# Projection and experts in one block without the barrier between them, and two row tiles of expert 0 multiplied while the routing is finished

## The chip, the cores and the metric

The kernel runs on one core of one Trainium2 chip. The metric is the device time of one execution in microseconds, as the median of three runs. The core has five engines with an instruction stream each: PE multiplies matrices, DVE and ACT work on vectors, POOL (GpSimd) issues the indirect DMAs, SP (SyncE) issues the plain ones.

## The reference, cut to what matters

2,048 prompt and 32 sample tokens of width 1,024 go through one layer: a mixer with an output projection, a layer norm, and a two-level mixture of experts whose result is added and normalised again.

```python
x = layer_norm(ALPHA * x + m, ln1_g, ln1_b)
x = layer_norm(ALPHA * x + hier_moe(x, w_router_group, w_router_expert, moe_w1, moe_w3, moe_w2),
               ln2_g, ln2_b)
# in hier_moe:
g_idx = jnp.argmax(p_grp, axis=-1)                  # one of 4 groups
top_v, top_i = lax.top_k(e_logits, TOP_K_INNER)     # 2 of its 4 experts
h = jax.nn.silu(jnp.einsum('nd,edf->nef', xt, moe_w1)) * jnp.einsum('nd,edf->nef', xt, moe_w3)
h = h * gates.astype(h.dtype)[..., None]
y = jnp.einsum('nef,efd->nd', h, moe_w2)
```

## The kernel before

Every matmul is made of three: each operand is split into a part that PE takes exactly (`hi`, a copy by ACT) and the rest (`lo`, a subtraction by DVE), and hi·hi, hi·lo and lo·hi are summed. There are 17 token tiles of 128 rows (the last has 32) and 16 experts.

**Two blocks.** The first block holds the mixer and, in `mix_project_phase`, the projection: for each token tile t PE multiplies (`project`), DVE adds and normalises, PE turns the normalised rows (`turn`) and multiplies them with the router weights (`route`, `scores`), and DVE copies the logits out (`logits_out`). The tiles go to the router in nine groups (`GROUPED`: seven pairs, then tile 14, then tiles 15 and 16; the last group is `LAST`, number 8). For each group DVE picks the experts (`assign`), PE counts (`counts`), DVE gives every row its slot (`places`), and POOL scatters rows into `xs_scr` and weights into `g_scr` (`scatter`), sorted by expert. The scatters of the last two groups stand in the second block. Between the blocks all five engines meet at a barrier; the second block is `moe_phase`.

**The gap.** After the barrier DVE does `assign` and `places` of the last group and `plan_steps`, which works out which expert and which rows each step takes. PE multiplies DVE's columns into a row, DVE copies it as `plan`. Slots 0 to 127 of expert 0 are filled from groups 0 to 6 or left zero (`reserve`), so that step 0's rows don't depend on the last groups; PE multiplies this tile in three parts (`first_part`) while the plan is made, the third one after DVE's `lo13`, the lo part of expert 0's first weights `w13`.

**Steps.** Then come 41 steps of 128 rows. In step s PE does `output(s-1)`, turns the hidden values of s (`ps_ht`), turns the rows of s+2 and multiplies `hidden(s+1)`. DVE does `h_lo(s-1)`, `x_lo(s+1)`, half of the next expert's `lo13` where this step is the first of an expert, the gated product `hid` of s, the other half, `evict(s-1)` and `lo2`. ACT does `h_hi`, `x_hi(s+1)`, `residual`, both halves of `hi13` and then the silu of s. At its end a step of DVE carries a piece of planning for the final gather: `ranks` in step 0, `slots` in step 2, `records` in step 3, `needed` in step 4. `later_experts` stands ahead of step 0. `then` makes DVE's sequencer wait for each of these small operations, so that the next step's plan entries are read only after the last of them.

SP loads rows (`load`), weights (`next_weights`) and gates (`load_gate`) in the order of the steps, one queue behind the other.

## Time and profile before

| | |
|---|---|
| time before, median of 3 runs | 1213.25 us (1211.74 to 1216.63) |
| span of the profiled execution | 1221.8 us |
| PE busy | 1127.9 us (92%) |
| DVE busy | 808.8 us (66%) |
| ACT busy | 538.7 us (44%) |
| mean granted PE clock | 0.969 |

The profile is of one execution; for it only the span from the first to the last instruction is given, no time beside it. The span is 8.5 us (0.7%) above the median of the runs, so a saving in microseconds is carried from the one to the other as it stands. PEclk is the granted clock of PE as a share of full speed: 1.00 is 2.4 GHz and 0.50 is 1.2 GHz. The barrier stands at 747 to 750 us, the first step at 773 us, the last output near 1187 us.

### The profile page before, as it was taken

The numbers are of one execution on the slowest core, as the hardware profiler recorded it, in microseconds if no ns is written. First come the engines' busy times: TensorE is split into PE (matmuls) and PEld (weight loads), VectorE is DVE, ScalarE is ACT, GpSimd is POOL, SyncE is SP. The second block draws the span as 40 slices with busy tenths as digits, with TensorE's granted clock in tenths as the row PEclk, the third lists the DMA queues.
The fourth block names the chain that finished last, engine by engine and source line by source line (L and its number), as shares of the span: only waits on it lengthen the run. The fifth ranks groups of instructions, "written<-read, shape, count | busy, mean of one in ns | idle before, by whom it ended". The sixth has DMA issues, their size and how long they took to land. (4 is left out here: it accounts for less than half of the span.)

```text
span 1221.8 us, 20871 instructions
## 1 busy us (share of the span) xinstructions
PE 1127.9 (92%) x5734; PEld 998.6 (82%) x5735; DVE 808.8 (66%) x1530; ACT 538.7 (44%) x703; POOL 188.0 (15%) x189
## 2 busy tenths in 40 slices
PE   6999999999999999999999985899998999999970
PEld 6999999999999999788888864677887887777750
DVE  5666455464346556667777766866755798888884
ACT  4465344443344444323222224444544676656530
POOL 1000000000001001002223313315001033221322
PEclk9999999999999999999999997899998999999995
DMA  5331597768776444524444228676766789788563
GB/s 184 124 105 57 134 138 131 76 155 98 92 83 217 189 159 152 197 69 139 149 161 172 105 63 273 234 267 208 265 230 245 271 309 356 292 294 294 192 223 137
DMA packets 86989, 221.08 MB, mean 181 GB/s; under 512 B 18992, under 2 KB 45648, under 8 KB 80656
## 3 DMA queue, kind: packets, MB, share of 16 engines
q1 hardware_dynamic: 57824, 129.90, 32.3%
q0 software_dynamic: 18160, 59.53, 14.6%
q10 hardware_dynamic: 10944, 30.95, 13.5%
q8 instruction: 26, 0.43, 0.1%
q14 instruction: 35, 0.29, 0.1%
HBM read 133.75 MB, written 86.58 MB: 180 GB/s over the span
## 5 line engine op out<-in xcount | busy, mean ns | idle before, releaser
L1462 PE MATMUL ps_h<-x_hi,xt_hi 128*128 x320 | 128.6, 402 | 2.7 <-issue 1.8
L1462 PE MATMUL ps_h<-x_hi,xt_lo 128*128 x320 | 125.0, 391 | 0.0
L1462 PE MATMUL ps_h<-w_lo,xt_hi 128*128 x320 | 124.9, 390 | 0.0
L287 PE MATMUL ps_vb_c<-x_hi,w_hi 128*128 (+1 forms) x320 | 114.6, 358 | 10.6 <-DVE x_lo L461 10.6
L287 PE MATMUL ps_vb_c<-x_hi,w_lo 128*128 (+1 forms) x320 | 113.9, 356 | 0.0
L287 PE MATMUL ps_vb_c<-x_lo,w_hi 128*128 (+1 forms) x320 | 113.2, 354 | 0.0
L287 PE MATMUL ps_va_b<-x_hi,w_lo 128*128 (+1 forms) x320 | 112.7, 352 | 0.0
L287 PE MATMUL ps_va_b<-x_hi,w_hi 128*128 (+1 forms) x320 | 112.6, 352 | 0.0
L287 PE MATMUL ps_va_b<-x_lo,w_hi 128*128 (+1 forms) x320 | 111.8, 349 | 0.0
L1119 DVE TENSOR_TENSOR w_lo<-x_hi_p,x_hi 128x2048 f32 (+1 forms) x32 | 73.1, 2286 | 7.3 <-ACT x_hi L1114 5.6
L476 DVE SCALAR_TENSOR_TENSOR xc<-vb,par,xc 128x416 f32<-128x416 f32 (+1 forms) x60 | 39.1, 652 | 56.1 <-ACT xc L348 52.3
L1462 PEld LDWEIGHTS ps_h<-x_hi,xt_hi 128*128 128x128 f32 x320 | 60.1, 188 | 18.8 <-issue 7.1
L1610 DVE TENSOR_TENSOR w_lo_p<-ps_o,w_hi_p 128x512 f32<-128x512 f32 x82 | 52.7, 685 | 28.4 <-PE ps_o L1442 26.7
L287 PEld LDWEIGHTS ps_vb_c<-x_hi,w_hi 128*128 128x128 f32 x320 | 61.1, 191 | 11.8 <-issue 8.8
L1462 PEld LDWEIGHTS ps_h<-x_hi,xt_lo 128*128 128x128 f32 x320 | 60.1, 188 | 12.6
L1462 PEld LDWEIGHTS ps_h<-w_lo,xt_hi 128*128 128x128 f32 x320 | 60.1, 188 | 11.6
L995 ACT ACTIVATE x_lo<-ps_r_i 128x1024 fp32r<-128x1024 f32 x17 | 17.5, 1027 | 113.0 <-PE ps_r_i L922 113.0
L1442 PE MATMUL ps_o<-w_hi,ht_hi 128*128 x164 | 52.7, 403 | 10.2 <-DVE ht_lo L1590 6.2
L287 PEld LDWEIGHTS ps_vb_c<-x_hi,w_lo 128*128 128x128 f32 x320 | 61.1, 191 | 0.9
L287 PEld LDWEIGHTS ps_vb_c<-x_lo,w_hi 128*128 128x128 f32 x320 | 61.1, 191 | 0.8
L1114 ACT ACTIVATE x_hi<-x_hi_p 128x2048 f32 (+1 forms) x32 | 59.3, 1905 | 4.1 <-PEq L801 4.1
L287 PEld LDWEIGHTS ps_va_b<-x_hi,w_lo 128*128 128x128 f32 x320 | 60.1, 188 | 0.8
(356 smaller groups left out, 2656.1 us busy)
## 6 DMA issues: line engine op xcount, KB each, us to landing
x_hi_p<-in_w SPq DMA_DIRECT2D x48, 1024.0 KB, 5.1
o_scr<-x_raw ACTq DMA_DIRECT2D x42, 512.0 KB
w_lo_p<-xs_scr SPq DMA_DIRECT2D x41, 512.0 KB
...
```

The lines of the kernel that those rows point to most:

```text
L287: mm = pe.matmul(ps[i][:, 0:CHUNK], w[:, i, k], x[:, k, bass.ds(c * CHUNK, CHUNK)], start=(k == 0 and n == 0), stop=(k == KT - 1 and n == 2))
L476: dve.scalar_tensor_tensor(out=xc[:, 0:n], in0=vb[:, k:k + n], scalar=col(CB0 + k), in1=xc[:, 0:n], op0=ALU.mult, op1=ALU.add).then_inc(s_ ...
L995: act.activation(x1_hi[par], ps_t, ACT.Copy).then_inc(s_x1t, 1)
L1114: act.activation(self.half(self.w13_hi, at, i), self.raw_half(i), ACT.Copy).then_inc(self.s_13hi, 1)
L1119: eng.tensor_tensor(self.half(self.w13_lo, at, i), self.raw_half(i), self.half(self.w13_hi, at, i).bitcast(F32), ALU.subtract).then_inc(se ...
L1442: mm = pe.matmul(ps_o[f][:], x[:, k], w[:, bass.ds(at, 1), k, f * 512:f * 512 + 512].rearrange("p o n -> p (o n)"), start=(k == 0 and n == ...
L1462: mm = pe.matmul(ps_h[par][:], x[:, par, k], w[:, bass.ds(at, 1), k].rearrange("p o n -> p (o n)"), start=(k == 0 and n == 0), stop=(k == ...
L1610: ins = dve.tensor_tensor(out[:, par, c], ps_o[f][:], flat(xr[:, slot(par, h), c]), ALU.add)
```

## The change

The barrier and the second block's opening go: each engine's projection code is called at the head of its expert code in one block. What the barrier guarded is guarded by waits on single semaphores (`handover`). Semaphores live to the end of the program. Two tiles of expert 0 instead of one are fixed ahead of the last groups (`FROZEN = 2`). PE turns tile 0 of expert 0 ahead of the last token tile and tile 1 behind it, and multiplies five of the six first parts around the counting. SP loads both row tiles ahead of the weights. ACT and DVE split these tiles between operations of the projection. `later_experts`, with part of the counting that `ranks` did, moves from the gap into step 1, `ranks` from step 0 to step 2, `slots` to step 3, `records` to step 4. Step 0 loses `hidden(1)`, since it is already done. The mixer zero-fills one more row tile.

```diff
+FROZEN = 2
...
-FILLS = 2 + 2 * NE + STEPS - STORED
+FILLS = 2 * FROZEN + 2 * NE + STEPS - STORED
...
         act.wait_ge(s_zero, 1)
-        act.dma_start(xs_scr[P:2 * P, :], zero).then_inc(s_zo, 16)
-        act.dma_start(g_scr[P:2 * P, :], zero[:, 0:1]).then_inc(s_zo, 16)
+        for i in range(1, 1 + FROZEN):
+            act.dma_start(xs_scr[i * P:(i + 1) * P, :], zero).then_inc(s_zo, 16)
+            act.dma_start(g_scr[i * P:(i + 1) * P, :], zero[:, 0:1]).then_inc(s_zo, 16)
...
-        dve.memset(self.start[:, 0:1], float(P))
-        self.then(dve, dve.tensor_scalar(self.run[:, 0:1], self.run[:, 0:1], float(P), None, ALU.max))
+        dve.memset(self.start[:, 0:1], float(FROZEN * P))
+        self.then(dve, dve.tensor_scalar(self.run[:, 0:1], self.run[:, 0:1], float(FROZEN * P), None, ALU.max))
...
-                                    self.wts[0:rows, t, c:c + 1], None).then_inc(self.s_gs, 16)
+                                    self.wts[0:rows, t, c:c + 1], None).then_inc(self.s_gs if n < len(GROUPED) - 2 else self.s_gl, 16)
...
-        block = ctx.enter_context(nc.Block())
...
-
-            sp.wait_ge(s_m, NT)
-            for half in (0, 1):
-                sp.dma_start(ew.raw_half(half), w13[0][:, half * (KT // 2):(half + 1) * (KT // 2)]).then_inc(ew.s_r13[half], 16)
-            sp.dma_start(ew.w2_raw[:], w2[0]).then_inc(ew.s_r2, 16)
-            sp.dma_start(ew.ln2[:], ln[:, 2:4]).then_inc(ew.s_ln2, 16)
-            sp.wait_ge(mx.s_st_out, 16)
-            for n in range(LAST - 5, LAST - 1):
-                sp.wait_ge(rt.s_sc[n % 4], rt.landed(n))
-            sp.wait_ge(rt.s_gs, 16 * TOPK * GROUPED[LAST - 1][0])
...
             scores(NT - 2)
+            ahead()
             turn(NT - 1)
             route(NT - 1)
...
+                if t == NT - 1:
+                    ahead()
                 act.wait_ge(s_tr, t + 1)
...
                     rt.gate_exp(act, n)
+            between()
             both_parts(NT - 1)
...
                 x1_low(t)
+            between()
             logits_out(NT - 1)
...
-        block = ctx.enter_context(nc.Block())
...
-            sp.dma_start(xg[:, 0], xs_scr[0:P, :]).then_inc(s_xg[0], 16)
+            project_sync(sp)
+            for n in range(LAST - 5, LAST - 1):
+                sp.wait_ge(rt.s_sc[n % 4], rt.landed(n))
+            for par in range(FROZEN):
+                sp.dma_start(xg[:, par], xs_scr[par * P:(par + 1) * P, :]).then_inc(s_xg[par], 16)
+            sp.wait_ge(handover.s_m, NT)
+            for half in (0, 1):
+                load_weights(sp, 0, half)
+            load_weights(sp, 0)
+            sp.dma_start(ln2, ln[:, 2:4]).then_inc(ew.s_ln2, 16)
+            sp.wait_ge(rt.s_gs, 16 * TOPK * GROUPED[LAST - 1][0])
+            sp.wait_ge(handover.s_rt, NT)
             sp.dma_start(consts[:, 0:NCONST], consts_in).then_inc(s_con, 16)
-            sp.dma_start(gate[:, slot(0, 0)], g_scr[0:P, :]).then_inc(s_g[0], 16)
+            for par in range(FROZEN):
+                sp.dma_start(gate[:, slot(par, 0)], g_scr[par * P:(par + 1) * P, :]).then_inc(s_g[par], 16)
+            sp.wait_ge(handover.s_st_out, 16)
             sp.wait_ge(s_plan, 1)
             for n in (LAST - 1, LAST):
                 sp.wait_ge(rt.s_sc[n % 4], rt.landed(n))
-            ahead = [load(1, 1), load(2, 0)]
+            ahead = load(2, 0)
             next_weights(sp, 1)
-            sp.wait_ge(rt.s_gs, 16 * TOPK * NT)
-            load_gate(1, 1, 0, ahead[0])
-            load_gate(2, 0, 1, ahead[1])
+            sp.wait_ge(rt.s_gl, 16 * TOPK * (NT - GROUPED[LAST - 1][0]))
+            load_gate(2, 0, 1, ahead)
...
-                if early(s, 1):
-                    pe.wait_ge(s_tot2, 1)
...
             def count_later():
 
                 pe.wait_ge(s_later, 1)
-                of = later.rearrange("p t e -> p (t e)")
-                pe.matmul(ps_o[1][:, 0:NT * NE], consts[:, C_TRI:C_TRI + P], of, start=True, stop=True)
-                pe.matmul(ps_o[0][:, 0:NT * NE], consts[:, C_ONE:C_ONE + P], of, start=True, stop=True).then_inc(s_cnt2, 1)
+                pe.wait_ge(s_plan, 1)
+                line, ones = (lambda t: t.rearrange("p e t -> p (e t)")), consts[:, C_ONE:C_ONE + P]
+                pe.matmul(line(below), consts[:, C_TRI:C_TRI + P], line(later), start=True, stop=False)
+                pe.matmul(line(below), ones, line(tot2), start=False, stop=True)
+                pe.matmul(total, ones, inc2[:, :, NT - 1], start=True, stop=True).then_inc(s_cnt2, 1)
...
-                if early(s, 1):
-                    count_later()
-                else:
+                if not early(s, 1):
                     output(s - 1, pe.value_load(plan[0:1, 0, bass.ds(s - 1, 1)], min_val=0, max_val=NE - 1))
...
-                if left:
+                if left and not early(s, 1):
                     hidden(s + 1, 1 - par, pe.value_load(plan[0:1, 0, bass.ds(s + 1, 1)], min_val=0, max_val=NE - 1))
-
-
-            rt.counts(pe, LAST, ps_c, squares[:, 1], squares[:, 2])
-            turn(0, 0, 0, squares[:, 0])
-
-            def first_part(x, w, there, count):
+                if isinstance(s, int) and s == 1:
+                    count_later()
...
+            def ahead():
+                pe.wait_ge(handover.s_s, NT)
+                turn(0, 0, 0, squares[:, 0])
+
+            project_tensor(pe, ahead)
+            turn(1, 1, 0, squares[:, 0])
             pe.wait_ge(ew.s_13hi, 2)
-            first_part(xt_hi, w13_hi, s_xhi, 1)
-
+            first_part(0, xt_hi, w13_hi, s_xhi, 1)
+            rt.counts(pe, LAST, ps_c, squares[:, 1], squares[:, 2])
+            first_part(0, xt_lo, w13_hi, s_xlo, 1)
+            first_part(1, xt_hi, w13_hi, s_xhi, 2)
             pe.wait_ge(s_con, 16)
             pe.wait_ge(s_vals, 1)
...
-            first_part(xt_lo, w13_hi, s_xlo, 1)
-            first_part(xt_hi, w13_lo, s_13lo, 2).then_inc(s_h, 1)
-            turn(1, 1, 0)
+            first_part(1, xt_lo, w13_hi, s_xlo, 2)
+            for s in range(FROZEN):
+                first_part(s, xt_hi, w13_lo, s_13lo, 2).then_inc(s_h, 1)
             pe.wait_ge(s_plan, 1)
...
                     act.activation(sil[:], ps_h[0][:, 0:FE], ACT.Silu).then_inc(s_sil, 1)
-                    x_hi(1, 1)
-                    residual(1, 1, 0)
                     act.wait_ge(s_sil, 1)
...
-            ew.hi13(act, 0, first)
+            project_scalar(act, lambda: x_hi(0, 0), lambda: ew.hi13(act, 0, first, (0,)))
+            ew.hi13(act, 0, first, (1,))
+            x_hi(1, 1)
             rt.gate_exp(act, LAST)
-
             act.wait_ge(rt.s_exp, LAST + 1)
             act.activation(idle[:], rt.gex[:, 0, 0:1], ACT.Silu)
-            x_hi(0, 0)
             ew.hi2(act, 0, first)
-            residual(0, 0, 0)
+            for s in range(FROZEN):
+                residual(s, s, 0)
...
-                if not early(s, 2):
+                if early(s, 2):
+                    dve.wait_ge(rt.s_sc[(LAST - 1 + s) % 4], rt.landed(LAST - 1 + s))
+                else:
                     dve.wait_ge(s_st[par], h * 16)
...
                     hidden(0, 0, 0)
-                    x_lo(1, 1)
-                    ranks()
...
+                if isinstance(s, int) and s == 1:
+                    later_experts()
                 if isinstance(s, int) and s == 2:
+                    ranks()
+                if isinstance(s, int) and s == 3:
                     slots()
-                if isinstance(s, int) and s == 3:
+                if isinstance(s, int) and s == 4:
                     records()
-                if isinstance(s, int) and s == 4:
                     needed()
                 if isinstance(s, int) and s == 5:
...
+                then(dve.tensor_tensor_scan(fin_e[:, 0], consts[:, C_ONE:C_ONE + NE], total, 0.0, ALU.mult, ALU.add))
+                then(dve.tensor_tensor(fin_e[:, 1], fin_e[:, 0], total, ALU.subtract))
+                then(dve.tensor_tensor(big, below.rearrange("p e t -> p t e"),
+                                       fin_e[:, 1].unsqueeze(1).broadcast_to((P, NT, NE)), ALU.add))
+                then(dve.tensor_tensor(big, big, later.rearrange("p e t -> p t e"), ALU.mult))
...
+            project_vector(dve, lambda: x_lo(0, 0))
+            dve.wait_ge(handover.s_lo, NT + 1)
             rt.assign(dve, LAST)
             rt.places(dve, LAST, ps_c)
             dve.wait_ge(s_con, 16)
             plan_steps()
-            x_lo(0, 0)
+            x_lo(1, 1)
+            copy_plan()
             ew.lo13(dve, 0, first)
             ew.lo2(dve, 0, first)
-            later_experts()
```

What PE has between the scores of the last token tile and the matmuls that make the plan (`ps_cnt` with `vals`), before:

```order
L801 UNCONDITIONAL_BRANCH
L1423 UNCONDITIONAL_BRANCH [waits barrier_Pool_Activation_PE_DVE_SP_release]
L746 MATMUL ps_cnt<-r_both,x_lo_p 128x32 [waits s_rread,s_rasg]
L747 MATMUL ps_cnt<-r_both,x_lo_p 128x32
L1429 MATMUL ps_x<-x_lo_p,w_lo_p 128x128 [waits s_xtlo,s_xg0]
...
L1494 MATMUL ps_h<-x_hi,xt_hi 128x512 [waits s_xthi,s_13hi]
...
L1505 MATMUL ps_cnt<-consts_sb,vals 1x59 [waits s_rread,s_vals,s_con]
```

and now, from the same place on (`ps_x` is a turn of rows, `ps_h` a first part, `ps_cnt` from `r_both` the counts of the last group):

```order
L1436 MATMUL ps_x<-x_lo_p,w_lo_p 128x128 [waits s_xtlo,s_xg1]
...
L1498 MATMUL ps_h<-x_hi,xt_hi 128x512 [waits s_xthi,s_13hi]
...
L752 MATMUL ps_cnt<-r_both,x_lo_p 128x32 [waits s_rread,s_rasg]
L753 MATMUL ps_cnt<-r_both,x_lo_p 128x32
L1498 MATMUL ps_h<-x_hi,xt_lo 128x512 [waits s_xtlo]
...
L1498 MATMUL ps_h<-x_hi,xt_hi 128x512 [waits s_xthi]
...
L1517 MATMUL ps_cnt<-consts_sb,vals 1x59 [waits s_rread,s_vals,s_con]
```

The barrier's two rows are gone, a turn and the first hi·hi part stand ahead of the counts, and the hi·hi part of tile 1 ahead of the plan's matmuls.

What ACT has from the router parts of tile 15 on (`parts`), before:

```order
L979 ACTIVATE parts<-ps_l 40x128 [waits s_l,s_rt]
L995 ACTIVATE x_lo<-ps_r_i 128x8x128 [waits s_rt,s_tr]
L979 ACTIVATE parts<-ps_l 40x128 [waits s_l,s_rt]
L801 UNCONDITIONAL_BRANCH
L1515 UNCONDITIONAL_BRANCH [waits barrier_Pool_Activation_PE_DVE_SP_release]
L1114 ACTIVATE x_hi<-x_hi_p 128x2048 [waits s_r13_0]
L1114 ACTIVATE x_hi<-x_hi_p 128x2048 [waits s_r13_1]
L737 ACT_TABLE_LOAD [waits s_rwts]
L737 ACTIVATE r_gex<-r_dif 128x10 [waits s_rm2]
L1574 ACT_TABLE_LOAD
L1574 ACTIVATE idle<-r_gex 128x1 [waits s_rexp]
L1525 ACTIVATE xt_hi<-ps_x 128x1024 [waits s_tx]
```

and now:

```order
L970 ACTIVATE parts<-ps_l 40x128 [waits s_l,s_rt]
L1536 ACTIVATE xt_hi<-ps_x 128x1024 [waits s_tx]
L988 ACTIVATE x_lo<-ps_r_i 128x8x128 [waits s_rt,s_tr]
L1110 ACTIVATE x_hi<-x_hi_p 128x2048 [waits s_r13_0]
L970 ACTIVATE parts<-ps_l 40x128 [waits s_l,s_rt]
L1110 ACTIVATE x_hi<-x_hi_p 128x2048 [waits s_r13_1]
L1536 ACTIVATE xt_hi<-ps_x 128x1024 [waits s_tx]
```

The split of tile 0 (`xt_hi`, out of `ps_x`) now stands ahead of the last token tile's, and the first half of `w13` (waits `s_r13_0`) ahead of its `parts`.

What SP issues from the last token rows on, before:

```order
L880 DMA w_hi_p<-in_x_rows 128x1024 [waits s_rsc0]
L885 DMA x_hi_p<-in_w 128x2048 [waits s_pm]
L885 DMA x_hi_p<-in_w 128x2048
L886 DMA x_hi_p<-in_w 128x2048
L887 DMA x_hi_p<-in_ln 128x2048
L801 UNCONDITIONAL_BRANCH [waits s_rsc1,s_rsc2,s_rsc0,s_rgs,s_rsc3,s_st_out]
L1286 UNCONDITIONAL_BRANCH [waits barrier_Pool_Activation_PE_DVE_SP_release]
L1329 DMA w_lo_p<-xs_scr 128x1024
L1330 DMA consts_sb<-in_consts 128x857
L1331 DMA gate<-g_scr 128x1
```

and now:

```order
L883 DMA w_hi_p<-in_x_rows 128x1024 [waits s_rsc0]
L1329 DMA w_lo_p<-xs_scr 128x1024 [waits s_rsc1,s_rsc2,s_rsc0,s_rsc3]
L1329 DMA w_lo_p<-xs_scr 128x1024
L1269 DMA x_hi_p<-in_w 128x2048 [waits s_pm]
L1269 DMA x_hi_p<-in_w 128x2048 x2
L1334 DMA x_hi_p<-in_ln 128x2048
L1337 DMA consts_sb<-in_consts 128x857 [waits s_rt,s_rgs]
L1339 DMA gate<-g_scr 128x1 x2
```

Two row loads that wait for the scatters of groups 3 to 6 (`s_rsc`) stand ahead of the weights, and the constants behind them.

## Rows read from the trace of the kernel before

**Rows 1.** Waits of PE from 784 us to the end: us in total, times, longest us
```profile
PE ps_o L1442 <- DVE ht_lo L1590: 6.2, 5, 2.6
```

**Rows 2.** Timeline of DVE across the barrier: start us, us, line, operation, [idle before]
```profile
746.89 0.18 DVE L1004 COPY x_raw<-ps_l 128x20 f32<-128x20 f32 x1 [1.77 <-PE ps_l L946]
...
750.29 0.16 DVE L707 TENSOR_REDUCE r_mx<-x_raw 128x2 f32<-128x8 f32 x1 [3.22 <-PEq L801]
```

**Rows 3.** Timeline of PE in the gap and at the first steps
```profile
741.71 1.09 PE L922 MATMUL ps_r_i<-x_lo_p,w_hi_p 128*128 128x128 f32 x8 [0.92 <-DVE w_hi_p L1052]
...
754.97 0.64 PE L746 MATMUL ps_cnt<-r_both,x_lo_p 128*128 128x32 f32 x2 [8.11 <-DVE r_both L730]
...
756.51 1.97 PE L1429 MATMUL ps_x<-x_lo_p,w_lo_p 128*128 128x128 f32 x8 [0.48 <-DMA w_lo_p<-xs_scr]
...
769.86 3.64 PE L1494 MATMUL ps_h<-w_lo,xt_hi 128*128 128x512 f32 x8 [1.39 <-DVE w_lo L1119]
...
776.85 1.07 PE L1429 MATMUL ps_x<-consts_sb,w_lo_p 128*128 128x128 f32 x8 [1.32 <-DVE xt_lo L1594]
```

**Rows 4.** Stretches: length; busy us (x) of PE, PEld, DVE, ACT, POOL; PEclk, DMA, GB/s
```profile
746.00:747.00 1.00, 0.61 (x2) 0.49 (x2) 0.11 (x1) 0.19 (x1) 0.00 (x0) 0.50 0.90 139
766.00:767.00 1.00, 1.00 (x5) 0.72 (x4) 1.00 (x1) 0.00 (x0) 1.00 (x1) 0.70 0.00 0
818.00:820.00 2.00, 2.00 (x6) 1.56 (x5) 0.00 (x0) 0.00 (x0) 1.39 (x2) 0.50 0.82 330
```

**Rows 5.** Timeline of POOL: row scatters of tile 13 and of the last tile
```profile
731.98 0.95 POOL L786 DMA_INDIRECT xs_scr<-w_lo_p,r_sli  x1 [0.30 <-issue]
...
761.79 0.85 POOL L786 DMA_INDIRECT xs_scr<-w_hi_p,r_sli  x1 [0.30 <-issue]
```

**Rows 6.** Timeline of SP: loads of weights, of rows 0 to 127, of rows 128 on
```profile
736.01 0.80 SPq L885 DMA_DIRECT2D x_hi_p<-in_w  x2
...
750.24 0.33 SPq L1329 DMA_DIRECT2D w_lo_p<-xs_scr  x1
...
767.63 1.52 SPq L1294 DMA_DIRECT2D w_lo_p<-xs_scr  x2
```

**Rows 7.** Line 885, the two halves of w13, from issue to landing
```profile
DMA to landing us min/median/max: 7.0/7.0/7.0
```

**Rows 8.** Timeline of DVE: places, weight split, steps 0 to 3
```profile
756.07 0.17 DVE L756 TENSOR_TENSOR x_raw<-ps_cnt,r_run 128x16 f32<-128x16 f32 x1 [1.16 <-issue]
...
765.34 4.47 DVE L1119 TENSOR_TENSOR w_lo<-x_hi_p,x_hi 128x2048 fp32r<-128x2048 f32 x2
...
783.70 0.42 DVE L1590 TENSOR_TENSOR ht_lo<-ps_ht,ht_hi 128x256 fp32r<-128x256 f32 x1 [1.60 <-issue]
...
787.37 0.47 DVE L1600 SCALAR_TENSOR_TENSOR hid<-x_hi_p,gate,ps_h 128x256 f32<-128x256 f32 x1
...
793.36 0.42 DVE L1590 TENSOR_TENSOR ht_lo<-ps_ht,ht_hi 128x256 fp32r<-128x256 f32 x1
...
803.03 0.42 DVE L1590 TENSOR_TENSOR ht_lo<-ps_ht,ht_hi 128x256 fp32r<-128x256 f32 x1 [1.27 <-issue]
...
815.93 0.42 DVE L1590 TENSOR_TENSOR ht_lo<-ps_ht,ht_hi 128x256 fp32r<-128x256 f32 x1 [1.15 <-issue]
```

**Rows 9.** Timeline of ACT: hi13 of expert 1, silu of step 1
```profile
779.82 3.70 ACT L1114 ACTIVATE x_hi<-x_hi_p 128x2048 f32 x2
...
783.77 0.38 ACT L1558 ACTIVATE x_hi_p<-ps_h 128x256 f32<-128x256 f32 x1 [0.25 <-PE ps_h L1462]
```

**Rows 10.** Stretches of DVE: later_experts, ranks, slots, records; its busy us, PEclk, DMA, GB/s
```profile
771.90:774.00 2.10, 1.96 (x8) 0.69 1.05 429
776.60:782.10 5.50, 5.08 (x19) 1.00 0.68 255
798.70:801.80 3.10, 2.79 (x11) 1.00 0.91 366
812.60:814.80 2.20, 2.04 (x6) 1.00 0.94 322
```

128 lines of the change are left out of this document (70 added, 58 removed).

## The prediction

> **What bounds the kernel now.** I read first who waits for whom on PE, then the timelines of the engines around the barrier. Behind the gap PE is the bound: from 784 us to the end its waits for `ht_lo` are 6.2 us in five places [rows 1], and PE is busy 92% of the span. What the gap gives or takes therefore reaches the end unless the first steps eat it. In the gap the chain is one of small operations: DVE copies the last logits at 746.89 and starts `assign` at 750.29 [rows 2], 3.2 us later, which is the barrier. PE counts at 754.97 and turns tile 0 at 756.51 after waiting for its load [rows 3]; DVE uses the counts at 756.07, starts `lo13` at 765.34 and reaches `h_lo(0)` at 783.70 [rows 8]. The granted clock is 0.50 from 746 us and falls again at 766 [rows 4]. In the first steps the waiting is the other way round: in step 3 PE gets its `ht_lo` late, DVE being at 815.93 [rows 8], and the clock falls to 0.50 behind that pause [rows 4].
>
> The times below are points in this one trace, whose span is 1221.8 us. The forecast subtracts the saving from the median 1213.25.
>
> **How many steps.** From the given inputs expert 0 gets 283 rows, 247 of them from groups 0 to 6. With two fixed tiles 9 rows stay zero and 36 come behind, so it keeps three tiles, and there are 41 steps either way. No step is saved or added, and the first steps of the experts stay at 1, 3, 6.
>
> **Term 1, up to the counts.** Barrier: 3.2 us gone for DVE if its own input is there. What now stands in that way:
>
> - SP loads tile 0 when group 6 has landed. POOL issued its last rows at 731.98 plus 0.95; for the last group the same issue ended at 762.64 and SP's next load came at 767.63 [rows 5, 6]. That is 5.0 us at most, so 737.9 at the latest; I take 737.5. The same load took 6.3 us under traffic (750.24 to PE's 756.51) [rows 3, 6]; nothing else of 512 KB is queued now, I take 4.5, so 742.0. PE turns tile 0 first and the last token tile from 743, not 741.71 [rows 3]: 1.3 us late.
> - The weights are issued at 738.3 instead of 736.01 [rows 6], behind 1 MB of rows. A half landed after 7.0 us [rows 7]; 1 MB at 429 GB/s [rows 10] is 2.4 us. So the first half lands between 745.3 (rows hidden in the start-up) and 747.7; I take 746.3. ACT copies it (half of 3.70 us, 1.85) [rows 9] ahead of the last `parts`, so these are at 748.2, and the logits 1.1 us later at 749.3. `assign` starts 0.9 us before 750.29 and ends (4.7 us later, 750.29 to 754.97) at 754.0.
> - PE does a hi·hi part before it counts. The second half lands at 748.7, ACT is done at 750.6, the part takes 3.64 us at half clock [rows 3], so 754.3, and the counts arrive 1.1 us later (754.97 to 756.07) at 755.4 against 756.07. **Term 1 is 0.6 us gained.** With everything in time it is the whole 3.2; if halves and rows come 2.5 us later, it is 2 us lost.
>
> Behind SP's weights stand 1 MB of norm weights and then the constants that `plan_steps` waits for. They now come behind half a MB more, but are issued some 3 us earlier; DVE needs them at 757.8. I price that at nothing, at worst 1 us.
>
> **Term 2, from the counts to `hid` of step 1.** Call the counts C. Before, `hid` of step 1 was at 787.37, C + 31.3 [rows 8]. It was late because DVE did `later_experts` (2.0 us) and `ranks` (5.1 of 5.5 us) [rows 10] and then read the plan (to 783.70). Now:
>
> - `lo13` started at C + 9.3 (765.34). `x_lo` of the first tile is out of the way (1.2), three small operations are added (0.2): C + 8.3. It takes 4.47 [rows 8]: C + 12.8.
> - Only then can PE do the last part of tile 0 and that of tile 1. PE has nothing else between C + 9 and C + 12.8, and the clock fell behind a shorter pause before [rows 4]. The first takes 3.64 at half clock; for the second I take half of it at full clock, 2.4: C + 18.8. All at full clock (half of 3.64 each) it is C + 16.4, all at half C + 20.1.
> - From there it is ACT's chain: turn of the hidden values 0.3, then from the turn of tile 2 (776.85) to the end of step 1's silu (783.77 plus 0.38) 7.3 us [rows 3, 9], in which the two halves of `hi13` of expert 1 stand ahead of the silu. So `hid` of step 1 at C + 26.4.
>
> **Term 2 is 31.3 − 26.4 = 4.9 us gained**, between 3.6 and 7.3 by the clock. The weights of expert 1 are asked for once the last group's rows have landed, about C + 12 (767.63 before) [rows 6], and land by C + 20 with 7.0 us [rows 7]; ACT wants them at C + 22: hidden.
>
> **Term 3, from `hid` of step 1 to `h_lo(3)`.** Before 815.93 − 787.37 = 28.6 us [rows 8]. DVE's work now:
>
> - to `h_lo(1)`: before 6.0 (to 793.36). `later_experts` is put at its end with the scan and difference that `ranks` had: 2.0 plus about 1.2, so 3.2. And since the plan is read only after the last small operation, the read is no longer hidden: 1.2 us, as between the end of `records` (814.8) and 815.93. Together 10.4.
> - to `h_lo(2)`: before 9.7 (793.36 to 803.03) with `slots` (2.8 of 3.1) in it. `ranks` without copy, scan and sums is about 3.4, but `output(1)` waits for `h_lo(1)` in either case. 9.8.
> - to `h_lo(3)`: before 12.9 with `records` (2.0). Now `slots` (3.0 with one operation more): 14.0.
>
> The sum is 34.2, and **term 3 is 5.6 us lost**. PE is done with `hidden(2)` 3 us before `h_lo(1)` arrives, so it pauses in step 1 as it did in step 3. If the clock falls there too, `output(1)` takes 1.6 us more, and the loss is 7.2. In step 4 `records` moves in beside `needed`, but PE has 9 us of its own work there, as much as DVE: nothing.
>
> **Sum:** 0.6 + 4.9 − 5.6 = 0.1 us less, a forecast of 1213.0 us. The extra zero fill is two DMAs on ACT in the mixer, where PE is the bound: nothing, at worst 1 us.
>
> **A rule weighed.** In term 1 the half weight lands after 7.0 us [rows 7] and the bandwidth of what is ahead of it. But the scatter of tile 14, held by the barrier before, is now issued at 743, and its rows are written at the same time. If the half's semaphore waited for them it would come at 743 + 2.5 (two scatters of 1.25 with their pause) + 5.0 [rows 5, 6], 750.5 instead of 746.3. Then `parts` at 752.4, logits 753.5, counts 759.6: term 1 is −3.5 and the sum −4.2, 1217.5, instead of 1213.0. The Trainium skill (DMA: Bandwidth & Descriptors, Queues, rings and completion order) says just this, that a semaphore increment lands only after every earlier write of that DMA engine, across its queues. No row here shows it for such a pair.
>
> **The rivals.** I call faster or slower what is beyond 0.5% (6.1 us), about what a measurement of this kernel can tell from no change.
>
> - **Forecast, 0.62:** the gap's gain is spent by DVE in steps 1 to 3. Range of its own 1209.5 to 1216.5: the best of the three terms 3.2 + 7.3 − 5.6 would be 4.9, the likely worst 0 + 3.6 − 7.2 = −3.6.
> - **Gain kept, 0.14:** the three small groups moved into steps hide under waits of DVE that I don't see, for example where `hid` waits for the silu. Then term 3 is only the two exposed plan reads, 2.4: 1.5 + 5.5 − 2.4 = 4.6, so 1208.6; with the whole barrier and full clock 3.2 + 7.3 − 2.4 = 8.1, 1205.1. Against it: in the old steps 1 and 3 DVE shows no idle time of that kind, 9.7 and 11.7 us of work in a row.
> - **Mixed writes, 0.08:** the half weight's semaphore waits for scattered rows, worked out above: 1217.5. For it speaks that both queues are busy from 743; against it that only what is written earlier on the same engine can count.
> - **The row load stalls the projection, 0.14:** `turn` of tile 0 stands ahead of the last token tile on PE, and everything that follows waits for that load. If group 6 lands late, 8 us after issue, the load goes out at 741 and, with 6.3 us, arrives at 747.3. The last token tile is then turned at 748.3 instead of 741.7, plus 1 us for the extra copy on ACT, and 1.9 for the half weight in front of `parts`: logits at 754.5, counts at 760.5, term 1 is −4.4. With 4.9 and −7.2 the sum is −6.7: 1220.0, slower. It decides from a load at about 747; up to 744 it costs under 2.
> - **It does not do what it says, 0.02:** more steps or a wait that orders the engines as the barrier did: 1213 and up.
>
> **Numbers.** Faster gets the outer third of "gain kept" and a little for terms not seen, 0.06. Slower gets half of the row load's, 0.07. The rest, 0.87, is within 0.5%. Range for 8 in 10: from 1208.5 (the middle of "gain kept") to 1217.5 (mixed writes).
>
> **What the new profile would show.** Right: no pause of all engines near 747; `assign` at 748 to 750; counts at 754 to 757; `hid` of step 1 near 782, 5 to 6 us earlier than 787.4; then `h_lo(3)` near 816 as before, with new idle time of PE before `output(1)` of 3 us and a granted clock under 1 there. Wrong in term 1: the last token tile's turn later than 744, or ACT waiting for `s_r13_0` past 747. Wrong in term 2: the clock at 1.00 throughout 767 to 773, or ACT waiting for expert 1's weights. Wrong in term 3: `h_lo(1)` less than 9 us behind `hid` of step 1.

## The result, and the profile after

The changed kernel takes 1221.04 us (median of 5, 1220.04 to 1223.07) where the kernel before takes 1214.03 on the same chip: 1.0064 of before, interval 1.0047 to 1.0080. A second comparison with 12 and 29 runs gave 1.0045, 1.0024 to 1.0066. In microseconds the ratios are 7.8 and 5.5 (the medians differ by 7.0 and 5.9). The forecast was 1213.0, and the result lies above the range's end of 1217.5. Ratios are of fast runs only: one execution of the kernel of experiment 2 with `slots` moved took 5447 us and is left out of its ratio.

Its profiled span is 1219.3 us, and that execution took 1221.04. Every run listed is 1.7 us longer than its span. By that the trace of before on which I predicted (span 1221.8) was an execution of 1223.5 us, at the top of what before shows (1210.9 to 1223.3 in all its runs). The first experiment therefore profiled before again. That execution, 1219.31 us, was again the longest of its twelve (median 1215.46), so spans of single profiles aren't compared below. What is compared are points behind a mark.

The traces reach the gap at different times. So I count from a mark ahead of the change: the start of PE's first logits matmuls of the last token tile but one. First the kernel before (second profile), then the changed kernel, timeline of PE:

```profile
733.33 0.58 PE L936 MATMUL ps_l<-x_lo 128*40 128x128 f32 x7
...
815.01 0.72 PE L1442 MATMUL ps_o<-w_hi,ht_hi 128*128 x2 [2.46 <-DVE ht_lo L1590]
...
827.69 0.38 PE L1479 MATMUL ps_ht<-consts_sb,hid 128*128 128x128 f32 x2
```

```profile
734.21 0.58 PE L927 MATMUL ps_l<-x_lo 128*40 128x128 f32 x7
...
741.69 1.07 PE L1436 MATMUL ps_x<-x_lo_p,w_lo_p 128*128 128x128 f32 x8 [0.97 <-issue]
...
749.59 0.61 PE L937 MATMUL ps_l<-stack,parts 40*128 40x20 f32 x2 [2.83 <-ACT parts L970]
753.32 3.78 PE L1498 MATMUL ps_h<-x_hi,xt_hi 128*128 128x512 f32 x8 [1.22 <-ACT x_hi L1110]
...
769.94 3.95 PE L1498 MATMUL ps_h<-w_lo,xt_hi 128*128 128x512 f32 x16 [1.72 <-DVE w_lo L1115]
775.59 0.72 PE L1447 MATMUL ps_o<-w_hi,ht_hi 128*128 x2 [0.60 <-DVE ht_lo L1599]
781.89 0.69 PE L1484 MATMUL ps_ht<-consts_sb,hid 128*128 128x128 f32 x2 [3.28 <-DVE hid L1609]
783.85 1.97 PE L1436 MATMUL ps_x<-consts_sb,w_lo_p 128*128 128x128 f32 x8 [1.27 <-DMA w_lo_p<-xs_scr]
...
817.32 0.72 PE L1447 MATMUL ps_o<-w_hi,ht_hi 128*128 x2 [3.87 <-DVE ht_lo L1599]
...
831.61 0.38 PE L1484 MATMUL ps_ht<-consts_sb,hid 128*128 128x128 f32 x2
```

The last row of each is ht(5), the turn of step 5's hidden values: 94.36 us behind the mark before, 97.40 after. The first rows after show tile 0 turned in time, the last logits late (PE waits 2.83 us for `parts`), and a new wait of 3.28 us in front of ht(1). The same for DVE after, to be held against [rows 2, 8]; the last three rows are `h_lo(1)`, `h_lo(2)` and `h_lo(3)`:

```profile
750.45 0.16 DVE L713 TENSOR_REDUCE r_mx<-x_raw 128x2 f32<-128x8 f32 x1
...
757.51 0.18 DVE L762 TENSOR_TENSOR x_raw<-ps_cnt,r_run 128x16 f32<-128x16 f32 x1 [2.56 <-PE ps_cnt L753]
...
765.41 4.47 DVE L1115 TENSOR_TENSOR w_lo<-x_hi_p,x_hi 128x2048 fp32r<-128x2048 f32 x2
...
781.36 0.47 DVE L1609 SCALAR_TENSOR_TENSOR hid<-x_hi_p,gate,ps_h 128x256 f32<-128x256 f32 x1
...
792.61 0.42 DVE L1599 TENSOR_TENSOR ht_lo<-ps_ht,ht_hi 128x256 fp32r<-128x256 f32 x1 [1.74 <-issue]
...
802.35 0.42 DVE L1599 TENSOR_TENSOR ht_lo<-ps_ht,ht_hi 128x256 fp32r<-128x256 f32 x1 [1.27 <-issue]
...
816.50 0.42 DVE L1599 TENSOR_TENSOR ht_lo<-ps_ht,ht_hi 128x256 fp32r<-128x256 f32 x1 [1.29 <-issue]
```

And ACT after: the half weight that was to land at 746.3 is waited for until 747.46, the second, expected at 748.7, until 751.35. `parts` stands behind the first one's copy, and step 1's silu behind `hi13` of expert 1.

```profile
747.46 1.91 ACT L1110 ACTIVATE x_hi<-x_hi_p 128x2048 fp32r<-128x2048 f32 x1 [2.73 <-DMA x_hi_p<-in_w]
749.28 0.25 ACT L970 ACTIVATE parts<-ps_l 40x128 f32<-40x128 f32 x1
751.35 1.91 ACT L1110 ACTIVATE x_hi<-x_hi_p 128x2048 fp32r<-128x2048 f32 x1 [1.82 <-DMA x_hi_p<-in_w]
...
776.89 3.70 ACT L1110 ACTIVATE x_hi<-x_hi_p 128x2048 f32 x2
780.49 0.37 ACT L1567 ACTIVATE x_hi_p<-ps_h 128x256 f32<-128x256 f32 x1
```

Times behind the mark, each the start of a row less the mark of its trace (ht(n) is the turn of step n's hidden values; the last three columns are from experiments 2, 4 and 5):

| us behind the mark | before, 1st profile | before again | after | slots moved | gap re-ordered | all, rows first |
|---|---|---|---|---|---|---|
| counts at DVE | 21.8 | 21.0 | 23.3 | 23.9 | 19.0 | 18.7 |
| lo13 of expert 0 | 31.1 | 30.4 | 31.2 | 31.8 | 27.7 | 27.8 |
| ht(0) | 40.9 | 40.4 | 39.5 | 40.1 | 36.0 | 36.1 |
| ht(1) | 53.6 | 52.8 | 47.7 | 48.2 | 44.1 | 40.7 |
| ht(2) | 63.1 | 62.3 | 62.1 | 63.1 | 60.8 | 58.1 |
| ht(3) | 73.0 | 72.2 | 72.3 | 73.4 | 71.1 | 68.4 |
| ht(4) | 86.9 | 84.5 | 87.5 | 82.8 | 87.0 | 77.9 |
| ht(5) | 96.7 | 94.4 | 97.4 | 93.6 | 96.9 | 88.7 |

Against before again, ht(1) is 5.1 us earlier, ht(2) 0.2 earlier, ht(3) 0.1 later, and at ht(5) the change is 3.0 us behind. So the gain of the gap is gone at ht(2), and the loss comes between ht(3) and ht(4). Two more profiles of kernels that differ from before in their zero fills alone have ht(5) at 94.4 and 94.6, where before again has 94.4.

### The profile page after: what moved, and what is told of

The parts are those of the page before. It is cut to its first block, busy times and chain, and to the rows that moved or that the text cites. A ratio compares the mean times of both kernels' runs of the same rounds, so it can differ in the third digit from the quotient of the medians.

```text
span 1219.3 us, 20842 instructions
## 1 busy us (share of the span) xinstructions
PE 1130.3 (93%) x5736; PEld 1001.9 (82%) x5737; DVE 808.5 (66%) x1532; ACT 538.1 (44%) x703; POOL 186.4 (15%) x189
## 4 chain that ended last, share of the span: by engine, by line
PE 70%; DMA 8%; DVE 8%; issue 5%; ACT 2%; DVEq 2%; POOL 1%; ACTq 1%; SPq 1%; POOLq 0%
PE ps_vb_c L292 14%; PE ps_va_b L292 14%; PE ps_h L1469 9%; PE ps_g L292 7%; PE ps_va_b L900 7%; PE ps_vb_c L900 7%; PE ps_o L1447 5%; DMA gate<-g_scr 4%; PE ps_r_i L301 2%; PE ps_x L1436 2%; DVE w_lo_p L1621 1%; DMA x_hi_p<-in_w 1%; PE ps_r_i L913 1%; DMA x_hi_p<-y_scr 1%; ACT x_hi L1110 1%
## 5 line engine op out<-in xcount | busy, mean ns | idle before, releaser
L1469 PE MATMUL ps_h<-x_hi,xt_hi 128*128 x312 | 125.8, 403 | 2.7 <-issue 2.2
L1469 PE MATMUL ps_h<-w_lo,xt_hi 128*128 x312 | 122.2, 392 | 0.0
L1469 PE MATMUL ps_h<-x_hi,xt_lo 128*128 x312 | 122.2, 392 | 0.0
L292 PEld LDWEIGHTS ps_vb_c<-x_hi,w_hi 128*128 128x128 f32 x320 | 61.8, 193 | 10.9 <-issue 7.7
L1469 PEld LDWEIGHTS ps_h<-x_hi,xt_lo 128*128 128x128 f32 x312 | 58.9, 189 | 12.3
L1469 PEld LDWEIGHTS ps_h<-w_lo,xt_hi 128*128 128x128 f32 x312 | 58.9, 189 | 11.3
L1447 PE MATMUL ps_o<-w_hi,ht_hi 128*128 x164 | 52.7, 403 | 11.3 <-DVE ht_lo L1599 6.8
```

The source lines that it names most:

```text
L292: mm = pe.matmul(ps[i][:, 0:CHUNK], w[:, i, k], x[:, k, bass.ds(c * CHUNK, CHUNK)], start=(k == 0 and n == 0), stop=(k == KT - 1 and n == 2))
L1447: mm = pe.matmul(ps_o[f][:], x[:, k], w[:, bass.ds(at, 1), k, f * 512:f * 512 + 512].rearrange("p o n -> p (o n)"), start=(k == 0 and n == ...
L1469: mm = pe.matmul(ps_h[par][:], x[:, par, k], w[:, bass.ds(at, 1), k].rearrange("p o n -> p (o n)"), start=(k == 0 and n == 0), stop=(k == ...
```

## The experiments

**1. Both kernels again, no work ahead, the fill alone.** The third is the changed kernel with its gap in the old order:

```
-            project_tensor(pe, ahead)
-            turn(1, 1, 0, squares[:, 0])
+            project_tensor(pe, lambda: None)
+            rt.counts(pe, LAST, ps_c, squares[:, 1], squares[:, 2])
+            ahead()
+            turn(1, 1, 0, squares[:, 0])
...
-            project_scalar(act, lambda: x_hi(0, 0), lambda: ew.hi13(act, 0, first, (0,)))
+            project_scalar(act, lambda: None, lambda: None)
...
-            project_vector(dve, lambda: x_lo(0, 0))
+            project_vector(dve, lambda: None)
```

and the fourth the kernel before with `for i in range(1, 3)` around its first pair of zero fills, and their count raised with it.

> The kernel before, unchanged, profiled again. Theory T (the traced execution of before was a long one): its span of 1221.8 us stood 8.5 us above the median of the timed runs, so the new profile has a span near 1212, and the 8 to 10 us that it is shorter lie in a place that can be named (the gap from 740 to 800 us, the hand-over to the experts, the mixer's waits, the end); the term of the prediction whose time comes from that place was worked out from a time that before usually doesn't take. Theory O (a fixed overhead): the profile costs before 8 us everywhere, the new span is again near 1221 and every stage is as in the first profile. Ratio to before 1.000 either way.

> The changed kernel again, on the same chip as the run above. Both theories: 1221 us (ratio 1.006), span within 2 us of its time, so a comparison of its profile with the new profile of before shows where the 7 us are. Rival C (the chip of the first comparison did it): ratio within 0.3% of 1.

> The changed kernel with one block and two frozen tiles, but nothing of the experts put ahead of the last router work: turn of tile 0, both halves of the split of expert 0's first weights and the first part stand behind the last counts, as in the kernel before. Theory S (the early work on PE, ACT and DVE delays the last logits and counts): counts come earlier and this kernel is 2 to 5 us faster than the changed one. Theory E (the loss is in the experts' first steps, where the late moves stand): it is 1 to 4 us slower than the changed one, since expert 0's work begins later and nothing is given back.

> The kernel before with one more pair of zero fills (512 KB and 0.5 KB) in the mixer, as the change has. The prediction put them at nothing, at worst 1 us: 1213 to 1215. Theory F (the fills push the mixer's or the scatter's transfers): 1217 or more.

Measured: 1215.46 (0.9984 of before, 0.9964 to 1.0003, span 1217.6), 1222.09 (1.0045), 1232.92 (1.0134, 1.0101 to 1.0166) and 1217.21 (1.0004, 0.9985 to 1.0024). Theory T holds in part: the new trace of before is 4.2 us shorter, and 2.7 us of that lie in the first steps, from ht(3) to ht(5) (23.8 against 22.2 us) and from ht(5) to ht(6) (10.4 against 9.3). Theory S is right in its first half, the counts come 5.6 us earlier (17.7 behind the mark), and wrong in the total: without the early work the kernel is another 11 us slower, so the early work is worth having once the rows and waits of the change are there. The fourth kernel shows no cost of one more pair of fills that the total can tell. The third shows the constants as a new wait, too: without the early work DVE waited 3.5 us for them in front of the plan.

**2. slots, records, parts, counts.** One edit each, on the changed kernel, except for the second, which is on the kernel before:

```
+                if isinstance(s, int) and s == 4:
+                    slots()                 # 2nd: records()
                 evict(s - 1, 1 - par, h - (1 - par))
...
-                if isinstance(s, int) and s == 3:
-                    slots()                 # 2nd: records()
```

```
-            between()
             both_parts(NT - 1)
+            between()
```

```
+            rt.counts(pe, LAST, ps_c, squares[:, 1], squares[:, 2])
             pe.wait_ge(ew.s_13hi, 2)
             first_part(0, xt_hi, w13_hi, s_xhi, 1)
-            rt.counts(pe, LAST, ps_c, squares[:, 1], squares[:, 2])
```

> The changed kernel with the DVE work of slots() (2.8 us) taken out of step 3, which splits weights and has no slack, and put into step 4 ahead of its eviction, where DVE waits 3.4 us for the output matmuls. Theory S3 (part of the loss is that the last token's slot work now stands in a step of DVE that was full before: PE waits 3.9 us for h_lo(3) instead of 2.5, and its clock drops behind that wait): PE waits under 1 us there, ht(1) to ht(5) takes 45 to 46 us instead of 49.7 (before 41.6), and the kernel is 3.5 to 5 us faster than the changed one, 1217 to 1218.5. Theory W (the wait is made up elsewhere): within 1 us of the changed kernel, 1221 to 1222.

> The kernel before with records() (2.1 us of DVE) moved from step 3 to step 4 ahead of its eviction. Theory S3: the same full step is in the kernel before, its PE wait of 2.5 us for h_lo(3) goes, the executions in which the clock drops behind it go too: 2 to 3 us faster than before, ratio 0.998. Theory W: ratio 1.000.

> The changed kernel with ACT's last both_parts ahead of the first half of the weight split instead of behind it. Theory G (the weights land later than the prediction had it, 747.4, and the last router piece stands behind them: `parts` 3.4 us later than before): the last logits come 2.5 to 3 us earlier, r_both too, but the counts matmuls stand behind the first expert part on PE, so ht(1) comes only 0 to 1.5 us earlier; total 1 us faster than the changed kernel. Rival R (the router chain sets ht(1) directly): 2.5 to 3 us faster.

> As the run above, with the counts matmuls on PE ahead of expert 0's first part too. Theory G: counts come 4 to 5 us earlier than in the changed kernel (12.2 to 11 us behind the turn of the last token tile, instead of 15.8), the plan and DVE's split of the low parts follow, and ht(1) comes 3 to 4 us earlier: 1218 to 1219. Rival P (PE or the weights' landing is the limit there, not the router chain): ht(1) under 1 us earlier and total within 1 us of the changed kernel.

Measured: 1217.80 (1.0011, 0.9992 to 1.0031), 1212.60 (0.9971, 0.9955 to 0.9988), 1221.33 (1.0039, 1.0026 to 1.0053), 1220.06 (1.0047, 1.0029 to 1.0065).

Theory S3 stands twice: with `slots` moved the ratio is 1.0011 where the changed kernel has 1.0045, some 4 us, and with `records` moved before itself is 3.5 us faster. With slots moved, PE's wait of 3.87 us is 0.86 and the clock stays up. The timeline of PE and a stretch (length; busy us of PE, PEld, DVE, ACT, POOL, with the instructions of each; PEclk, DMA, GB/s), then the same stretch of the changed kernel in its second profile:

```profile
826.87 0.73 PE L1447 MATMUL ps_o<-w_hi,ht_hi 128*128 x2 [0.86 <-DVE ht_lo L1599]
...
818.00:824.00 6.00, 6.00 (x33) 5.04 (x33) 5.59 (x17) 2.36 (x3) 0.00 (x0) 1.00 0.89 361
```

```profile
818.00:824.00 6.00, 3.95 (x12) 3.16 (x13) 1.95 (x3) 0.00 (x0) 0.00 (x0) 0.77 0.77 264
```

Moving `parts` alone gave little, as theory G said: `r_both`, what PE counts from, 3 us earlier, ht(1) not. The counts are no earlier either (23.9 behind the mark), since PE still does the part that needs the second half of the weights ahead of them. But with counts first as well, counts came 4.2 us earlier (19.1 behind the mark) and ht(1) came 1.8 us later: theory G's size was wrong. DVE shows what took its place:

```profile
761.24 0.18 DVE L1703 TENSOR_TENSOR ecol<-r_run,r_start 128x16 f32<-128x16 f32 x1 [4.03 <-DMA consts_sb<-in_consts]
```

The constants' load (0.4 MB, L1337), from issue to landing, behind the weights and the norm's 1 MB:

```profile
DMA to landing us min/median/max: 15.3/15.3/15.3
```

The total did not move either way.

**3. The gap re-ordered.** Both edits on `parts` and counts, and on SP the constants and gates ahead of w2 and the norm's rows at the end; step 1's silu and hid ahead of the split (early silu):

```
             for half in (0, 1):
                 load_weights(sp, 0, half)
-            load_weights(sp, 0)
-            sp.dma_start(ln2, ln[:, 2:4]).then_inc(ew.s_ln2, 16)
...
                 sp.dma_start(gate[:, slot(par, 0)], g_scr[par * P:(par + 1) * P, :]).then_inc(s_g[par], 16)
+            load_weights(sp, 0)
...
             load_gate(2, 0, 1, ahead)
+            sp.dma_start(ln2, ln[:, 2:4]).then_inc(ew.s_ln2, 16)
```

```
                 h_hi(s - 1)
+                if early(s, 2):
+                    silu()                  # DVE: hidden(s, par, h) behind h_lo
                 if left:
                     x_hi(s + 1, 1 - par)
```

> The changed kernel with the gap re-ordered: router parts ahead of the weight split on ACT, counts ahead of expert 0's first part on PE, the plan's matmuls ahead of tile 1's part, and on SP the 0.4 MB of constants and the gates ahead of expert 0's w2, the last layer norm's 1 MB behind tile 2's gate. Theory G (the plan and with it the release of the raw weight buffer set expert 1's start: in the kernel with parts and counts ahead alone, DVE waited 4.0 us for the constants, issued behind 4 MB of weights): DVE's lo13 begins 27 to 28.5 us behind the last tile but one's logits instead of 31.2 (before 30.4), ht(2) comes 2.5 to 3.5 us earlier than in the changed kernel, total 3 us faster than that, 1218.5 to 1219.5. Rival M (the transfers of weights and rows together set it): lo13 still at 30 or later, total within 1 us of the changed kernel.

> The changed kernel with step 1's silu and hid ahead of the split of expert 1's weights on ACT and DVE, which takes away PE's idle 3.3 us in front of ht(1). Theory K (ht(1) is not what expert 1 waits for: its chain is raw buffer free, weights landed, split by ACT and DVE, hidden(2)): ht(1) 3 us earlier, ht(2) at most 1.3 us earlier, total within 1.5 us of the changed kernel. The prediction's own reading (what ht(1) gains is carried on): ht(2) and the total 3 us earlier.

> The re-ordered gap together with slots() moved to step 4. If the two causes are separate, their gains add: 3 + 4.3 us off the changed kernel, 1214 to 1215.5, 1 to 2 us under the kernel before. If they are one wait seen twice, it is no faster than the slots move alone (1218).

> All of the above: gap, slots and silu. Theory K: 0 to 1.5 us faster than the run above. Carried-on reading: 3 us faster.

Measured: 1230.30 (1.0113), 1222.41 (1.0053, 1.0028 to 1.0078), 1225.04 (1.0084), 1226.20 (1.0081). Three of the four say nothing on theory G, through a fault of mine: DVE waits for the norm's rows ahead of step 0, so the load that I had moved back stopped it. The row is from the first of the four.

```profile
779.65 0.48 DVE L1609 SCALAR_TENSOR_TENSOR hid<-x_hi_p,gate,ps_h 128x256 f32<-128x256 f32 x1 [12.71 <-DMA x_hi_p<-in_ln]
```

The silu run stands. ht(1) comes 4.7 us behind ht(0) instead of 8.2, but ht(2) 22.0 instead of 22.6, and the total is that of the changed kernel. That is what theory K forecast: what ht(1) gains is not carried on. But the trace doesn't show the chain that theory K names. Step 2 is still expert 0's, its third tile, and expert 1's weights, split by 784.0 in the changed kernel, are first used in `hidden(3)` at 797.3. What PE waits for ahead of `hidden(2)` are the rows of step 3, which it turns first:

```profile
785.69 1.97 PE L1436 MATMUL ps_x<-consts_sb,w_lo_p 128*128 128x128 f32 x8 [3.80 <-DMA w_lo_p<-xs_scr]
```

**4. The gap again, with that wait of DVE in step 5.** `dve.wait_ge(ew.s_ln2, 16)` stands in front of `count_pairs()`.

> The re-ordered gap again, with DVE's wait for the last layer norm's rows moved behind step 5, so that nothing early stands behind that load. Theory G: lo13 at 28.4 us behind the last tile but one's logits as in the run before (31.2 in the changed kernel), ht(0) at 36.5 to 37.5, ht(2) at 59 to 60 instead of 62.05, total 2.5 to 3 us faster than the changed kernel, near 1219. Rival M (expert 1's start hangs on its weights' transfer, not on the plan): lo13 earlier, ht(2) within 1 us of 62.

> The same with slots() in step 4. Separate causes: 2.5 to 3 us faster than the slots move alone (1217.8), 1214.5 to 1215.5, at or 1 us under the kernel before. One wait seen twice, or rival M: 1217 to 1218.

> The same with step 1's silu and hid early too. Theory K from the silu run (ht(1) early gave ht(2) nothing): no faster than the run above, within 1 us.

Measured: 1220.68 (1.0043, 1.0022 to 1.0064), 1217.03 (1.0010, 0.9993 to 1.0027), 1215.41 (0.9998, 0.9984 to 1.0011). lo13 and ht(0) are 3.5 us earlier as expected, the constants land 8.2 us after issue. ht(2) is only 1.2 us earlier, between theory G and rival M, and the total is that of the changed kernel. With slots moved as well it is that of slots alone (1.0010 against 1.0011), so the two gains do not add, as rival M forecast (its reason, the transfer of expert 1's weights, isn't shown either); the early silu gives 1.6 us more at most, inside the intervals. The rows of step 3 are late, and the timeline of SP (with PE's row) says why:

```profile
761.18 0.36 SPq L1290 DMA_DIRECT2D w_lo_p<-xs_scr  x1
762.38 4.73 SPq L1269 DMA_DIRECT2D x_hi_p<-in_w  x3
773.73 0.36 SPq L1299 DMA_DIRECT2D gate<-g_scr  x1
774.14 0.43 SPq L1347 DMA_DIRECT2D x_hi_p<-in_ln  x1
775.38 0.35 SPq L1290 DMA_DIRECT2D w_lo_p<-xs_scr  x1
...
780.97 1.97 PE L1436 MATMUL ps_x<-consts_sb,w_lo_p 128*128 128x128 f32 x8 [4.04 <-DMA w_lo_p<-xs_scr]
```

L1290 at 775.38 is that load. It stands behind the gate of tile 2, for which SP waits from 767 to 773.7 until the last gates have been scattered. The same load goes out 46.1 us behind the mark in before again and 46.1 in the changed kernel, 43.0 here.

**5. Six fills, rows first, records again.** `range(1, 7)` around the pair of fills in the kernel before; and in the last kernel of 4:

```
             next_weights(sp, 1)
+            third = load(3, 1)
             sp.wait_ge(rt.s_gl, 16 * TOPK * (NT - GROUPED[LAST - 1][0]))
```

> The kernel before with six pairs of zero fills (3 MB of rows) where it has one. Theory F (a fill costs time in the mixer): five more pairs cost 2.5 to 10 us, 1217.5 to 1225 where before has 1215. The prediction's reading (nothing, hidden under the mixer): within 1 us of before.

> The re-ordered gap with slots and silu moved, and SP's load of step 3's rows ahead of its wait for the last gates. Theory Q (that queue position takes back what the plan gained): PE's wait of 4.0 us for the rows in front of turn(3) goes, ht(2) at 57.5 to 58.5 behind the last tile but one's logits instead of 60.9, total 2.5 to 3.5 us faster than the same kernel without it (0.9998 of before), 0.9975 of before. Rival: the rows come no earlier, as their transfer stands behind the weights' anyway; within 1 us of it.

> The kernel before with records moved, again: 0.997 of before as in its first run. If it is 1.000 now, the first ratio was of the chip or of chance.

Measured: 1228.31 (1.0102, 1.0073 to 1.0131), 1214.33 (0.9998, 0.9981 to 1.0014), 1211.73 (0.9965, 0.9947 to 0.9983). Five more pairs of fills do cost, 12.4 us by the ratio. The waits of PE between 100 and 200 us (total, times, longest) are one line in each kernel: before again, changed kernel, six pairs.

```profile
PE ps_r_i L296 <- DVE xc_lo L481: 0.9, 1, 0.9
```

```profile
PE ps_r_i L301 <- DVE xc_lo L487: 1.8, 1, 1.8
```

```profile
PE ps_r_i L296 <- DVE xc_lo L482: 12.6, 1, 12.6
```

The timeline of ACT with six pairs:

```profile
157.69 5.69 ACTq L414 DMA_DIRECT2D o_scr<-x_raw  x1
163.60 0.52 ACT L341 ACTIVATE vb<-ps_vb_c 128x416 f32<-128x416 f32 x1 [23.29 <-issue]
```

ACT issues the fills, and with six pairs in its queue one issue takes 5.69 us; the copy that DVE and PE wait for comes behind it. By this wait the first extra pair costs 0.6 us (0.9 in four profiles with one pair, 1.4 to 2.2 and mostly 1.5 in those with two, 3.8 in one), five extra pairs 11.7. The 0.6 is read from the wait alone; the total of the kernel with one more pair (1.0004, 0.9985 to 1.0024) neither shows nor excludes it. Nor do the marks: they lie at 732.5 to 734.3 us in the four profiles with one pair and at 730.0 to 737.0 in those with two.

With step 3's rows first, issued 35.7 us behind the mark instead of 43.3, ht(2) is at 58.1 (theory Q expected 57.5 to 58.5), and ht(5) 5.7 us ahead of before. Nothing else was changed, so this load's place in SP's queue is shown to hold ht(2). The total does not follow: 0.9998 of before, as without it. The best version is the kernel before with `records` moved, twice.

## Why the prediction was wrong

**The step that failed is term 3, "5.6 us lost".** It was 8.1, it was weighed against a trace in which before already paid, and the largest of its parts had another cause. In the prediction's own pieces, from `hid` of step 1 (781.36) on:

| us | before, both profiles | worked out | after |
|---|---|---|---|
| to `h_lo(1)` | 6.0 | 10.4 | 11.3 |
| to `h_lo(2)` | 9.7 | 9.8 | 9.7 |
| to `h_lo(3)` | 12.9 | 14.0 | 14.1 |
| sum | 28.6 | 34.2 | 35.1 |

- *Up to `h_lo(1)`* the size is nearly right and the reason is not. The prediction gave it to DVE's small operations and foresaw a pause of PE of 3 us ahead of `output(1)`. That pause isn't there: PE comes late to `hidden(2)`, at 785.8, and has work until `h_lo(1)` comes. From ht(1) to ht(2) PE takes 14.4 us instead of 9.5. Of these 4.9 us, 1.5 lie ahead of the turn of step 3's rows, mostly a wait for their load; 1.9 are that turn and `hidden(2)`, which begin at a granted clock of 0.50 behind the waits; 1.2 are the counting matmuls that the change put there, and 0.3 `output(1)`. Only in the last kernel of experiment 5, where the rows come early, does PE wait for DVE in step 1 (1.6 and 1.1 us).
- *Step 3* costs 1.3 us more than before, and here the cause given was right: that step of DVE is full, and `slots` is longer than `records`. PE waits 3.87 us for `h_lo(3)` instead of 2.46.
- *Behind `h_lo(3)`* I counted nothing, because before's clock fell there too [rows 4]. That fall belonged to the one execution. In three other profiles with before's step 3 PE pauses 2.5 to 2.6 us, the granted clock stays at 1.00 over the next 6 us (before again below), and ht(3) to ht(4) takes 12.3 to 12.4 us, 13.9 only in the first. In all eight profiles with `slots` in step 3 the pause is 3.8 to 3.9 us, the clock falls to 0.50, and the way to ht(4) is 14.9 to 16.1. So the 1.6 us that the prediction put under "if the clock falls there too" are lost, in step 3, not in step 1. Term 3 is 6.5 + 1.6 = 8.1 us. Taking `slots` out of the step gives some 4 us back.

```profile
815.00:821.00 6.00, 5.99 (x31) 5.12 (x32) 3.56 (x10) 2.23 (x3) 3.52 (x4) 1.00 0.66 263
```

**Term 1, 0.6 gained, is 2.3 lost** (counts 23.3 behind the mark, 21.0 before). The rows came in time, which refutes the rival of the stalled projection. Both halves of the weights were too late, and the second one decides, since PE does a part that needs it ahead of the counts. The view of the chain that ended last, for the changed kernel:

```profile
737.39 13.94 DMA x_hi_p<-in_w
751.35 1.92 ACT x_hi L1110
753.32 3.78 PE ps_h L1498 x8
...
765.67 7.26 POOL g_scr L796
...
774.40 4.59 DMA g_scr<-r_wts,r_sli
...
780.31 3.50 DMA w_lo_p<-xs_scr
783.85 1.97 PE ps_x L1436 x8
```

The second half took 13.9 us from issue and was there at 751.35, 2.6 us later than worked out. The prediction put it 2.4 us behind the first. The view of the line of [rows 7] in before again has 7.0 and 10.9 us for the two, issued 0.4 us apart, so 4.3 us between them (3.9 in the changed kernel):

```profile
DMA to landing us min/median/max: 7.0/9.0/10.9
```

The first half took 10.5 us (736.92 to 747.46) and made the logits late. That alone didn't set the counts: with `parts` ahead of its copy they came no earlier (23.9), and with the counts ahead of the part they came at 19.1. Whether scattered rows held the halves' semaphores (the rival of mixed writes) or other transfers took their bandwidth isn't separated. Where w2 and the norm's rows come later, the first half is used 12.8 to 13.5 us behind the mark in seven profiles, and 13.1 to 14.1 in the others, which doesn't decide it.

**Term 2, 4.9 gained, is 7.4** (C + 23.9), at the top of its bounds: PE ran at a granted clock of 1.00 from 769 us on, 3.95 us for both last parts. (In its sum the second part, half of it at full clock, is 2.7 us and not 2.4.) The gain is worth little, and that is what the sum of terms hid: ht(1) is 5.1 us earlier and ht(2) 0.2. PE turns step 3's rows ahead of `hidden(2)`. Their load, which the prediction doesn't mention, stands in SP's queue behind the gate of tile 2, and this one waits until GpSimd has scattered the last gates. The chain above goes this way, through one scatter of 7.3 us (7.7 in before again). That scatter begins as DVE begins `lo13` of expert 0 (765.67 and 765.41), and ends when DVE is done with it and with the lo part of w2 behind it:

```profile
769.81 2.27 DVE L1124 TENSOR_TENSOR w_lo<-x_hi_p,w_hi 128x2048 fp32r<-128x2048 f32 x1
```

DVE ends at 772.1 here and the scatter at 772.9. In 18 of the 20 profiles one scatter begins within 0.8 us of `lo13` and ends 0.7 to 1.1 us behind the lo part of w2. In the other two (no work ahead; parts and counts ahead) the scatters are over before `lo13` begins, and each takes under 1 us. No run tests the cause by itself. If it is DVE's work that holds GpSimd, the load of step 3's rows is tied to `lo13`, and that is as late as before (31.2 against 30.4). The load goes out 46.1 us behind the mark in both kernels. Three experiments bear on it: in the silu run ht(1) moved and PE then waited 3.80 us for these rows; in experiment 4 all of the gap came 3.5 us earlier, the load 3.1, and ht(2) 1.2; in experiment 5 the load alone moved, by 7.6 us, and ht(2) came 2.8 us earlier.

The three terms give −2.3 + 7.4 − 8.1 = −3.0 us, the 3.0 at ht(5). That the misses of terms 1 and 2 (2.9 and 2.5) nearly cancel is luck. So is `h_lo(3)` at 816.50, where "near 816" was forecast: behind the mark it is 0.6 us later than in the trace that the forecast was made on, and 1.4 later than in before again. **Two costs outside the gap** were missing. The fill, put at "nothing, at worst 1 us", costs 0.6 by PE's wait. The end costs 1.0, which nobody looked for: the drain of GpSimd at the end of the block. From the view of that line, before again and changed kernel (duration min/median/max in ns, start):

```profile
L1135 POOLq DRAIN  x1: 6602/6602/6602, 1210.8 to 1210.8; - x1
```

```profile
L1131 POOLq DRAIN  x1: 7580/7580/7580, 1211.5 to 1211.5; - x1
```

It is 6.60 us in all profiles with two blocks and 7.58 in all with one, and the other engines are done before it ends. That the one block's drain is longer because it has more to clear is argued, not shown. Both costs are smaller than what one execution differs from the next: from ht(5) to the end the profiles take 386.9 to 390.8 us with two blocks and 387.5 to 390.4, once 394.3, with one.

Before has a second drain of GpSimd, at the barrier. It is what the barrier's 3.2 us were. DVE, the last of the others, was through at 745.0 in before again, and GpSimd's drain ended at 748.3:

```profile
L801 POOLq DRAIN  x1: 20368/20368/20368, 727.9 to 727.9; - x1
...
L801 DVEq DRAIN  x1: 218/218/218, 744.8 to 744.8; - x1
```

**Sum:** 3.0 + 0.6 + 1.0 = 4.6 us. The comparisons say 5.5 and 7.8, with some 2 us of uncertainty each, so 4.6 lies inside the second's interval and 1 us below the first's. One to three us are left. They may be chance, or the falls of clock that before pays only sometimes. What stays open with them: the last kernel of experiment 5 is 5.7 us ahead at ht(5) and should, less 1.6, win by 4; it won 0 (−2.3 to +1.7).
